# Two-layer mLSTM and mixture-of-experts decoder: last layer on 256 of 272 columns in two token tiles, output squares summed by GpSimd

## Chip, cores and metric

One core of a Trainium2 chip (trn2) runs the whole computation in one launch. The metric is the device time of that launch in microseconds (us); lower is better. Names of engines: PE is TensorE, PEld its weight loads, DVE VectorE, ACT ScalarE, POOL GpSimd, SP SyncE, which issues all DMAs here.

## What is computed

A decoder trunk of two layers on 256 tokens of width 1024. 16 learned meta tokens are put in front, so 272 positions run through both layers; they are dropped at the end:

```python
def reference(x, meta_tokens, ..., norm_final):
    h = jnp.concatenate([meta, x], axis=1)            # 16 + 256 positions
    for l in range(DEPTH):                            # DEPTH = 2
        h = h + hybrid_mixer(rmsnorm(h, norm_mix[l]), ...)
        h = h + hier_moe(rmsnorm(h, norm_ffn[l]), ...)
    return rmsnorm(h, norm_final)[:, N_META:]         # N_META = 16
```

`hybrid_mixer` makes q, k, v, gates and four convolution streams by one input projection, runs four heads of a causal mLSTM (keys 128 wide, values 256 wide) beside a gated causal convolution of width 3, and ends in one output projection. `hier_moe` routes every position to one of 4 groups and to 2 of its 4 experts (16 experts in all, SwiGLU, 256 wide). Positions meet only in the mixer: a position reads keys and values of the earlier ones, and two earlier positions in the convolution.

## The kernel before

Activations lie transposed in SBUF: `h_t` is 128 partitions x 8 blocks of the width x 272 positions. Each large product is split into f16 parts (high and low), so one dense weight tile of 128 x 1024 costs 8 steps of three matmuls each (`three`, L1385, called by `dense_step`, L1390):

```python
def dense_step(n, k, rhi, rlo):
    cols = slice(k * P, (k + 1) * P)
    slot = n % RING
    return three(acc[n % 2][:, 0:T], w_hi[:, slot, cols], w_lo[:, slot, cols], rhi[:, k, :], rlo[:, k, :],
                 k == 0, k == KT - 1)
```

with T = 272. A layer has 64 such tiles: 14 for each head (q, k, two of v, two each of the mLSTM gate GM, of CX, CC, CB and GC, the convolution's streams), then 8 of the output projection. SP loads a tile into a ring of 7 (`raw`), ACT makes its high part (L583), DVE its low part (L855), PE waits for `lo_done`.

**Mixer.** Between the dense tiles of a head PE does, in a fixed order written out by hand, transposes of v (L1666), the scores (L1674, three key blocks of 128, 128 and 16 keys, each against the queries from its own start on), the numerators (L1683: query tiles t = 0, 1, 2, each over key blocks s = 0 to t), and transposes of the normalised heads (L1690, three tiles of 128, 128 and 16 positions in each of two banks). At the start of a layer `decay_arguments` (L1409) transposes a floor row, DVE copies it (`a_col`, L1118), and ACT makes the decays (L606).

**Output projection.** For each output tile m, DVE adds it into `h_t` (L1216), ACT squares the new tile into `norm_buf[:, m]` (`square_h`, L731), and PE runs `turn_h` (L1422) one tile later. For each of three token tiles (`TILE_AT`, starts 0, 128, 144) it does a router product (L1427, 128x20), a product of the squares with a column of 1/1024 that sums them over the width (L1434, 128x1), after a wait for the ACT square of that tile, and a transpose of `h_t` (L1445). All are f32 and the profile shows router and square products as two passes. ACT and DVE then split the transposes into f16 parts (`tokens_hi` L740, `tokens_low` L1204).

**Routing and experts.** DVE ranks the experts of each token (L1253 to L1324), PE counts places (L1721, L1725), DVE makes 0/1 placing matrices `pick` (L927, L934), 64 slots an expert. Four rounds ("quads") of 4 experts follow. PE gathers tokens into slots (`gather_k` L1485, first half of the first quad L1742), five parts for each of 8 width blocks: two high, three low (the third tile has its high and low part in one); then gate and up products (L1559), hidden transposes (L1530), down products (L1543), `slots_back` (L1510, L1518), and `combine` (L1452), in which four matmuls for each of 8 blocks return the slots to 272 positions and DVE adds them (L1005). ACT and DVE split the down weights (L651, L922). In the last quad the mean squares for the next norm (L1381) are laced in. Expert weights are loaded as their buffers come free (SP L457, L467). At the very end ACT makes the scale (L588, L590), DVE the normalised blocks (L888), and SP stores eight of them (L524), positions 16 on. GpSimd masks decays (L562) and takes one power for each head (L567), a 128x3 tile; in between it is free.

The code knows `FIRST`, the first position that a layer needs, as a list of zeros; where it isn't zero, `TILE_AT` gives tiles of 128 from there on.

Of the kernel before, what the change touches and what calls it, by code (L numbers as in the profile page):

```python
# [62 lines left out]
FIRST = [0] * DEPTH  # L63
# [7 lines left out]

X_SCALE = 8.0
# [24 lines left out]
DENSE = HEADS * PER_HEAD + KT  # L97
RING = 7
# [62 lines left out]
def build(nc, h_in, params, norm_final, dense_w, moe_w, out):  # L161
    with ExitStack() as ctx:
# [35 lines left out]
        a_col = sb("a_col", [P, TT, GROWS])  # L198
# [123 lines left out]
        sq_tok_ready = sem("sq_tok_ready")  # L322
        ms_tok_ready = sem("ms_tok_ready")
# [205 lines left out]
        def _(pool):  # L529
# [27 lines left out]
            for l in range(DEPTH):  # L557
                for i, h in enumerate(DECAY_ORDER):
                    pool.wait_ge(decay_ready, (l * HEADS + i + 1) * TT)
                    for s in range(TT):  # L560
                        at, w = CAUSAL_AT[s], T_SIZE[s]
                        pool.affine_select(out=decay[:, h, at:at + w], in_=decay[:, h, at:at + w], compare_op=ALU.is_ge,  # L562
                                           fill=0.0, base=0, pattern=[[1, w]], channel_multiplier=-1)\
                            .then_inc(decay_masked, 1)
                for h in range(HEADS):
                    pool.wait_ge(var_ready, l * HEADS + h + 1)
                    pool.tensor_tensor(stat[:, 4, :], stat[:, 3, :], half[:, :], ALU.pow).then_inc(pow_ready, 1)  # L567
# [3 lines left out]
        def _(act):  # L571
# [13 lines left out]
            def rms(i):  # L585

                act.wait_ge(ms_ready, i + 1)
                act.activation(rstd[:, :], misc[:, 0:T], ACT.Ln, bias=eps[:, 0:1]).then_inc(ln_ready, 1)  # L588
                act.wait_ge(ln_ready, i + 1)
                act.activation(rstd[:, :], rstd[:, :], ACT.Exp, scale=-0.5).then_inc(rstd_ready, 1)  # L590
# [18 lines left out]
            def head(l, h):  # L609
# [3 lines left out]
                for i in range(PER_HEAD):  # L613
# [9 lines left out]
                    if i == CC0:  # L623
                        act.wait_ge(num_ready, hd + 1)
                        for t in range(TT):
                            act.activation(hm[:, t, :], num[:, t, 0:DV], ACT.Square,
                                           accum_out=ssq[:, t:t + 1]).then_inc(ssq_ready, 1)
                        act.activation(den[:, :], num[:, :, DV], ACT.Copy).then_inc(ssq_ready, 1)
                    if i == CB0:
                        act.wait_ge(f_ready, hd + 1)  # L630
                        for t in range(TT):
                            act.activation(hm[:, t, :], num[:, t, 0:DV], ACT.Copy,  # L632
                                           scale=stat[:, 5, t:t + 1]).then_inc(hm_ready, 1)
                    if i in (GM0, GM0 + 1, CX0, CX0 + 1, GC0, GC0 + 1):
# [7 lines left out]
                        act.activation(dst[:, i % 2, :], acc[i % 2][:, 0:T], func, scale=UNSCALE)\  # L642
# [22 lines left out]
            def spill_rounds(l, first, last):  # L665

                with act.Fori(first, last) as rd:
                    with act.Fori(0, QUADS) as q:
# [28 lines left out]
                        for k in range(KT):  # L697
                            ins = act.activation(norm_buf[:, k, :], h_t[:, k, :], ACT.Square)
# [11 lines left out]
            for l in range(DEPTH):  # L710
# [17 lines left out]
                def square_h(k):  # L728

                    act.wait_ge(h_mixed, l * KT + k + 1)  # L730
                    act.activation(norm_buf[:, k, :], h_t[:, k, :], ACT.Square).then_inc(sq_tok_ready, 1)  # L731
# [77 lines left out]
                for k in range(KT):  # L809
                    act.wait_ge(h_added, ((l + 1) * QUADS - 1) * KT + k + 1)  # L810
                    act.activation(norm_buf[:, k, :], h_t[:, k, :], ACT.Square).then_inc(sq_ready, 1)
# [12 lines left out]
        def _(dve):  # L824
# [54 lines left out]
            def norm(i, gain, l=None):  # L879
# [7 lines left out]
                for k in range(KT):  # L887
                    dve.scalar_tensor_tensor(norm_buf[:, k, :], h_t[:, k, :], gain[:, k:k + 1], rstd[:, :],  # L888
# [92 lines left out]
            def take_back():  # L981

                return dve.tensor_copy(back[:, :, :],
                                       misc_h[:, BACK_AT:BACK_AT + 2 * T].rearrange("p (a t) -> p a t", a=2))
# [19 lines left out]
            def add_expert(m):  # L1004
                return dve.tensor_tensor(h_t[:, m, :], num[:, (m + 2) % 3, 0:T], h_t[:, m, :], ALU.add)  # L1005

            def spill_rounds(l, first, last):

                with dve.Fori(first, last) as rd:
                    with dve.Fori(0, QUADS) as q:  # L1010
# [21 lines left out]
                        take_back().then_inc(spill_step, 1)  # L1032
# [22 lines left out]
                        for m in range(KT):  # L1055
                            spill_wait(dve, it, 31 + 2 * m)
                            dve.tensor_tensor(h_t[:, m, :], num[:, 0, 0:T], h_t[:, m, :], ALU.add)\
# [3 lines left out]
            for l in range(DEPTH):  # L1061
                norm(l, prm(l, C_MIX, C_MIX + KT), l)


                def evacuate(h, i):

                    dve.wait_ge(tiles_done, l * DENSE + h * PER_HEAD + i + 1)
                    dst = {Q: q_t[:, :], K: k_t[:, 0:T], V0: v_t[:, 0, 0:T], V0 + 1: v_t[:, 1, 0:T]}[i]
                    dve.tensor_scalar(dst, acc[i % 2][:, 0:T], UNSCALE, None, ALU.mult).then_inc(qkv_ready, 1)
# [31 lines left out]
                for h in range(HEADS):  # L1101
# [3 lines left out]
                    for i in range(PER_HEAD):  # L1105
# [5 lines left out]
                        b, ct = acc[i % 2][:, 0:T], i % 2  # L1111
# [4 lines left out]
                        if i == V0 + 1 and h == 0:  # L1116
                            dve.wait_ge(a_col_ps, l + 1)
                            dve.tensor_copy(a_col[:, :, :],  # L1118
                                            misc[:, 0:TP].rearrange("p (t g) -> p t g", t=TT)[:, :, 0:GROWS])\
                               .then_inc(a_col_ready, 1)  # L1120
                        if i == scores_at(h) + 1:
# [3 lines left out]
                            for s in range(TT):  # L1125
                                at, w = CAUSAL_AT[s], CAUSAL_W[s]
# [727 lines left out]
```

## Time and profile before

| | |
|---|---|
| median of 3 runs | 746.09 us |
| lowest and highest | 744.25 and 748.53 us |
| the profiled execution's own time | 748.47 us |
| its span in the profile | 746.4 us |
| instructions | 13223 |
| granted TensorE clock over the span | 0.971 |

The profile shows one execution, with times from its span's start. Shares of busy time are averages over stages; what an edit is worth is read from the chain that ended last and from the idle time in front of each instruction. A matmul's shown duration holds its pipeline and overlaps the next; what it costs in a stream is the distance between starts. Where a row gives busy times by stretch, its columns are: stretch, its length, busy us (instructions) of PE, PEld, DVE, ACT and POOL, the granted TensorE clock, the DMA share, and GB/s. Layer 0 takes about 0 to 373 us, layer 1 the rest: dense tiles of heads to 567, output projection to 603, routing to 614, the quads to 736, the last norm to the end.

### The profile page before, as it was taken

How to read it: one execution, taken by the hardware profiler on the slowest of the kernel's cores; microseconds unless marked ns; L12 is line 12 of the kernel's file. 1: busy time of each engine (PE TensorE's matmuls, PEld its weight loads, DVE VectorE, ACT ScalarE, POOL GpSimd, SP SyncE). 2: the span in 40 equal slices, each digit the busy share in tenths (PEclk: the TensorE clock that was granted, in tenths of full speed). 3: DMA queues.
4: the chain of work that ended last, by engine and by line, in shares of the span. 5: the costliest groups of instructions: out<-in, count | busy, mean ns of one | idle time of the engine just before them, and what ended most of it. 6: DMA issues, size and time to landing. Idle time of an engine off the chain costs nothing.

```text
span 746.4 us, 13223 instructions
## 1 busy us (share of the span) xinstructions
PE 705.8 (95%) x5374; PEld 504.1 (68%) x5374; DVE 458.4 (61%) x844; ACT 335.7 (45%) x581; POOL 16.9 (2%) x53
## 2 busy tenths in 40 slices
PE   8999999999997999999769999999999979999984
PEld 5788888888786464554447888888888954554533
DVE  6757466573744676767557674846656356767754
ACT  6464344444512572563636434434436134563642
POOL 2100000000000000000001000000000000000000
PEclk8999999999998999999989999999999989999997
DMA  8448849384420599996514495884835009999911
GB/s 301 148 139 315 303 161 392 104 324 149 144 83 1 184 408 409 409 408 258 179 59 133 153 381 180 305 304 149 292 108 188 12 1 346 409 408 409 405 52 57
DMA packets 48160, 171.15 MB, mean 229 GB/s; under 512 B 5472, under 2 KB 6496, under 8 KB 48096
## 3 DMA queue, kind: packets, MB, share of 16 engines
q1 hardware_dynamic: 48096, 170.26, 61.6%
q8 instruction: 45, 0.74, 0.4%
q14 instruction: 19, 0.16, 0.1%
HBM read 169.19 MB, written 1.05 MB: 228 GB/s over the span
## 4 chain that ended last, share of the span: by engine, by line
PE 85%; DVE 8%; ACT 4%; issue 2%; DVEq 0%; POOL 0%; ACTq 0%; POOLq 0%
PE acc L1386 15%; PE acc L1559 15%; PE acc L1387 15%; PE acc L1388 15%; PE num L1452 4%; PE num L1683 3%; PE num L1543 3%; DVE raw L922 3%; PE misc L1381 2%; PE acc L1543 2%; PE misc L1434 1%; PE misc L1427 1%; PE b_s L1485 1%; PE b_t L1485 1%; ACT norm_buf L651 1%
## 5 line engine op out<-in xcount | busy, mean ns | idle before, releaser
L1386 PE MATMUL acc<-x_parts,w_hi 128*128 128x272 f16 x896 | 250.7, 280 | 0.3
L1388 PE MATMUL acc<-x_parts,w_lo 128*128 128x272 f16 x896 | 250.4, 280 | 0.0
L1387 PE MATMUL acc<-x_parts,w_hi 128*128 128x272 f16 x896 | 250.4, 280 | 0.0
L855 DVE SCALAR_TENSOR_TENSOR w_lo<-raw,w_hi 128x1024 f16<-128x1024 f32 x128 | 154.6, 1219 | 38.5 <-ACT w_hi L583 38.4
L583 ACT ACTIVATE w_hi<-raw 128x1024 f16<-128x1024 f32 x128 | 130.0, 1053 | 30.3 <-DMA raw<-dense_w 30.2
L1559 PE MATMUL acc<-m_raw,x_parts 128*64 128x512 f32 x512 | 113.8, 596 | 0.0
L1386 PEld LDWEIGHTS acc<-x_parts,w_hi 128*128 128x128 f16 x896 | 88.1, 98 | 22.8 <-issue 6.6
L1388 PEld LDWEIGHTS acc<-x_parts,w_lo 128*128 128x128 f16 x896 | 87.8, 98 | 16.3
L1387 PEld LDWEIGHTS acc<-x_parts,w_hi 128*128 128x128 f16 x896 | 87.7, 98 | 15.4
L1559 PEld LDWEIGHTS acc<-m_raw,x_parts 128*64 128x64 f32 x512 | 35.1, 137 | 66.2 <-issue 65.4
L1005 DVE TENSOR_TENSOR h_t<-num,h_t 128x272 f32<-128x272 f32 x64 | 26.8, 439 | 23.4 <-PE num L1452 22.7
L922 DVE SCALAR_TENSOR_TENSOR raw<-raw,norm_buf 128x1024 f16<-128x1024 f32 x32 | 37.7, 1220 | 4.7 <-ACT norm_buf L651 4.7
L1386 PE MATMUL acc<-y_hi,w_hi 128*128 128x272 f16 x128 | 36.4, 284 | 1.1 <-issue 1.1
L922 DVE SCALAR_TENSOR_TENSOR w_lo<-m_raw,w_hi 128x1024 f16<-128x1024 f32 x32 | 37.0, 1217 | 0.0
L1388 PE MATMUL acc<-y_hi,w_lo 128*128 128x272 f16 x128 | 36.3, 284 | 0.0
L1387 PE MATMUL acc<-y_lo,w_hi 128*128 128x272 f16 x128 | 36.3, 284 | 0.0
L1134 DVE SCALAR_TENSOR_TENSOR u<-acc,scratch 128x272 f32<-128x272 f32 x16 | 7.0, 438 | 46.9 <-PE acc L1388 46.9
L1452 PE MATMUL num<-v_flat,y_hi 128*128 128x272 f16 x128 | 32.2, 288 | 3.3 <-DVE y_lo L1001 2.5
L632 ACT ACTIVATE v_flat<-num,stat 128x256 f32<-128x256 f32 x24 | 9.6, 471 | 56.2 <-DVE stat L1172 56.2
L781 ACT ACTIVATE sig_m<-acc,slot_gate 128x256 f32<-128x256 f32 x16 | 7.6, 473 | 58.8 <-PE acc L1559 58.8
L1452 PE MATMUL num<-v_flat,y_lo 128*128 128x272 f16 x128 | 31.9, 286 | 0.0
L651 ACT ACTIVATE norm_buf<-raw 128x1024 f16<-128x1024 f32 x32 | 31.9, 1047 | 0.0
(250 smaller groups left out, 904.0 us busy)
## 6 DMA issues: line engine op xcount, KB each, us to landing
m_raw<-moe_w SPq DMA_DIRECT2D x160, 512.0 KB, 10.4
raw<-dense_w SPq DMA_DIRECT2D x128, 512.0 KB, 4.6
raw<-moe_w SPq DMA_DIRECT2D x32, 512.0 KB, 15.1
h_t<-h_in SPq DMA_DIRECT2D x4, 272.0 KB, 3.7
out_t<-norm_buf SPq DMA_DIRECT2D x8, 128.0 KB, 2.0
prm_all<-params SPq DMA_DIRECT2D x1, 293.0 KB, 5.4
fin_gain<-norm_final SPq DMA_DIRECT2D x1, 4.0 KB, 4.0
```

What stands on the lines that cost most here:

```text
L583: act.activation(w_hi[:, slot, :], raw[:, raw_slot(n), :], ACT.Copy, scale=W_SCALE).then_inc(hi_done, 1)
L651: act.activation(down_hi[p][:, i, :], down_slot(p, i), ACT.Copy, scale=W_SCALE)\
L855: dve.scalar_tensor_tensor(w_lo[:, slot, :], raw[:, raw_slot(n), :], W_SCALE, w_hi[:, slot, :], ALU.mult, ALU.subtract).then_inc(lo_done, 1)
L922: dve.scalar_tensor_tensor(down_lo[p][:, i, :], down_slot(p, i), W_SCALE, down_hi[p][:, i, :], ALU.mult, ALU.subtract).then_inc(down_split, 1)
L1005: return dve.tensor_tensor(h_t[:, m, :], num[:, (m + 2) % 3, 0:T], h_t[:, m, :], ALU.add)
L1386: pe.matmul(dst, hi, rhi, start=first, stop=False)
L1387: pe.matmul(dst, hi, rlo, start=False, stop=False)
L1388: return pe.matmul(dst, lo, rhi, start=False, stop=last)
L1452: mm = pe.matmul(num[:, (m + 2) % 3, 0:T], part[:, p, m * P:(m + 1) * P], back[:, p, :], start=(p == 0 and part is ys_hi), stop=(p == 1 an ...
L1543: mm = pe.matmul(y_ps(p, dh)[rows, :], hid_part[:, p, f, rows], w[:, f * 2 + e, dh * 512:(dh + 1) * 512], start=(f == 0 and part == 0), st ...
L1559: mm = pe.matmul(acc[p][e * SLOTS:(e + 1) * SLOTS, :], xg[:, k, at:at + SLOTS], gu_slot(p, kp * 2 + e)[:, k % 2 * 512:(k % 2 + 1) * 512], ...
L1683: mm = pe.matmul(num[:, t, 0:DV + 1], s_w[0:T_SIZE[s], s, t * P:(t + 1) * P], v_n[0:T_SIZE[s], s, :], start=(s == 0), stop=(s == t))
```

## The change

`FIRST` becomes 0 for layer 0 and 16 for layer 1. From it come the columns and tiles of everything in layer 1:

```diff
-FIRST = [0] * DEPTH
+FIRST = [0] * (DEPTH - 1) + [N_META]
 TILE_AT = [R_START if first == 0 else list(range(first, T, P)) for first in FIRST]
+Q_TILES = [(T_START, T_SIZE) if first == 0 else (TILE_AT[l], [P] * len(TILE_AT[l])) for l, first in enumerate(FIRST)]
+def wanted(l, i):
+    if i in (K, V0, V0 + 1):
+        return slice(0, T)
+    if i in (CX0, CX0 + 1, CC0, CC0 + 1):
+        return slice(max(FIRST[l] - (CONV_K - 1), 0), T)
+    return slice(FIRST[l], T)
+def kept(l):
+    return slice(FIRST[l], T)
+def normed(i):
+    return slice(0 if i < DEPTH else N_META, T)
+def causal(l, s):
+    first = max(FIRST[l], T_START[s])
+    return slice(first, T), slice(CAUSAL_AT[s] + first - T_START[s], CAUSAL_AT[s] + CAUSAL_W[s])
```

So layer 1 has token tiles at 16 and 144, which makes the existing branches for fewer than three tiles take effect (four parts in `gather_k`, no `place_low`, fewer ranks). `dense_step` uses `wanted`, with `kept` columns for the output projection:

```diff
+                at = wanted(l, n % PER_HEAD if n < HEADS * PER_HEAD else None)
+                return three(acc[n % 2][:, at], w_hi[:, slot, cols], w_lo[:, slot, cols], rhi[:, k, at], rlo[:, k, at],
...
-                for t in range(TT):
-                    mm = pe.transpose(misc[:, t * P:(t + 1) * P], a_floor[:, t * P:(t + 1) * P], ident[:, :])
+                blocks = [t * P for t in range(TT)] + (Q_TILES[l][0] if FIRST[l] else [])
+                for i, at in enumerate(blocks):
+                    mm = pe.transpose(misc[:, i * GROWS:(i + 1) * GROWS], a_floor[0:GROWS, at:at + P],
+                                      ident[0:GROWS, 0:GROWS])
...
-                            for t in range(TT):
-                                for s in range(t + 1):
+                            for t, at in enumerate(Q_TILES[l][0]):
+                                key_blocks = [s for s in range(TT) if T_START[s] < at + P and T_START[s] < T]
+                                for s in key_blocks:
...
-                                for t in range(TT):
-                                    mm = pe.transpose(bank[:, t * P:t * P + T_SIZE[t]],
+                                for t, (at, n) in enumerate(zip(*Q_TILES[l])):
+                                    mm = pe.transpose(bank[:, at:at + n], hm[0:n, t, v * P:(v + 1) * P], ident[0:n, 0:n])
```

The scores use `causal`; the evacuations, sigmoids, convolution, gating, `h_t` updates, squares, `take_back` and `combine` take `wanted` or `kept` columns; the last norm (L1381, L588, L590, L888) takes 256. With five transposed blocks, the copy into `a_col` has 180 columns in layer 1 where it had 108.

In both layers the squares are summed on GpSimd before PE sees them:

```diff
+                for k in range(1, KT - 1):
+                    pool.wait_ge(sq_tok_ready, l * KT + k + 1)
+                    if k > 1:
+                        pool.wait_ge(sq_summed, l * (KT - 2) + k - 1)
+                    pool.tensor_tensor(norm_buf[:, 0, kept(l)], norm_buf[:, 0, kept(l)], norm_buf[:, k, kept(l)], ALU.add)\
+                        .then_inc(sq_summed, 1)
...
-                pe.wait_ge(sq_tok_ready, l * KT + k + 1)
-                for t, at in enumerate(TILE_AT[l]):
-                    mm = pe.matmul(misc[:, MS_AT + t:MS_AT + t + 1], norm_buf[:, k, at:at + P], mean[:, 0:1],
-                                   start=False, stop=(k == KT - 1), skip_group_check=True)
                 if k == KT - 1:
+                    pe.wait_ge(sq_summed, (l + 1) * (KT - 2))
+                    for t, at in enumerate(TILE_AT[l]):
+                        pe.matmul(misc[:, MS_AT + t:MS_AT + t + 1], norm_buf[:, 0, at:at + P], mean[:, 0:1],
+                                  start=False, stop=False, skip_group_check=True)
+                    pe.wait_ge(sq_tok_ready, (l + 1) * KT)
+                    for t, at in enumerate(TILE_AT[l]):
+                        mm = pe.matmul(misc[:, MS_AT + t:MS_AT + t + 1], norm_buf[:, KT - 1, at:at + P], mean[:, 0:1],
+                                       start=False, stop=True, skip_group_check=True)
```

## Rows read from the trace of the kernel before

**Rows 1.** The page: the chain that ended last, by engine

```profile
PE 85%; DVE 8%; ACT 4%; issue 2%; DVEq 0%; POOL 0%; ACTq 0%; POOLq 0%
```

**Rows 2.** Busy times by stretch: layer 1's output projection, and its routing

```profile
571.00:601.00 30.00, 29.89 (x265) 26.69 (x263) 11.18 (x17) 7.88 (x15) 0.00 (x0) 1.00 0.17 54
...
606.00:611.00 5.00, 3.65 (x26) 2.67 (x27) 4.25 (x22) 0.04 (x1) 0.00 (x0) 0.52 0.00 0
```

**Rows 3.** Timeline of PE, layer 1, head 0, around five dense tiles

```profile
412.80 2.96 PE L1683 MATMUL num<-v_n,s_w 128*128 128x257 f32 x12
415.70 0.29 PE L1386 MATMUL acc<-x_parts,w_hi 128*128 128x272 f16 x1
...
429.61 0.55 PE L1690 MATMUL b_s<-ident,v_flat 128*128 128x128 f32 x3
430.08 0.60 PE L1690 MATMUL b_t<-ident,v_flat 128*128 128x128 f32 x3
430.62 0.29 PE L1386 MATMUL acc<-x_parts,w_hi 128*128 128x272 f16 x1
```

**Rows 4.** The chain, one quad's end: gather, slots_back, combine

```profile
692.07 1.06 ACT norm_buf L651
...
695.57 1.49 PE acc L1543 x12
...
698.25 1.09 PE b_t L1485 x10
699.34 0.28 PE misc L1510 x12
699.62 0.36 PE misc L1518 x6
...
701.51 2.49 PE num L1452 x20
```

**Rows 5.** Timeline of PE, layer 1, head 1: value transposes and scores

```profile
447.31 0.82 PE L1666 MATMUL num<-ident,v_flat 128*128 128x128 f32 x6
447.96 1.00 PE L1674 MATMUL b_s<-norm_buf,k_t 128*128 128x272 f32 x6
```

**Rows 6.** The chain in the output projection of layer 1: one turn_h, then the last

```profile
581.68 0.58 PE misc L1427 x6
582.26 0.65 PE misc L1434 x6
582.91 0.38 PE num L1445 x3
...
602.27 0.67 PE misc L1434 x6
```

**Rows 7.** Timeline of ACT: squares of tiles 1, 6 and 7 of layer 1

```profile
574.14 0.43 ACT L731 ACTIVATE norm_buf<-h_t 128x272 f32<-128x272 f32 x1
...
595.28 0.43 ACT L731 ACTIVATE norm_buf<-h_t 128x272 f32<-128x272 f32 x1 [3.37 <-DVE h_t L1216]
...
601.40 0.43 ACT L731 ACTIVATE norm_buf<-h_t 128x272 f32<-128x272 f32 x1 [1.05 <-DVE h_t L1216]
```

**Rows 8.** Groups of POOL instructions, by form

```profile
L567 POOL TENSOR_TENSOR stat<-stat,half 128x3 f32<-128x3 f32 x8 | 6.8, 852 | 299.3 <-DVE stat L1162 299.3
L562 POOL TENSOR_SCALAR_AFFINE_SELECT norm_buf<-norm_buf 128x128 f32<-128x128 f32 x16 | 4.4, 293 | 240.9 <-ACT norm_buf L606 240.3
```

**Rows 9.** Timeline in the routing of layer 1

```profile
605.15 0.65 DVE L1267 TENSOR_REDUCE scratch<-scratch 128x60 f32<-128x480 f16 x1
...
609.44 0.63 PE L1742 MATMUL acc<-scratch,w_lo 128*128 128x256 f16 x2
```

**Rows 10.** Chain and timeline at the end: last split of down weights, stores

```profile
721.68 1.06 ACT norm_buf L651
...
740.06 4.38 SPq L524 DMA_DIRECT2D out_t<-norm_buf  x8
```

**Rows 11.** Busy times by stretch, behind the last expert loads

```profile
710.00:720.00 10.00, 10.00 (x58) 3.63 (x56) 4.72 (x7) 3.22 (x5) 0.00 (x0) 1.00 0.14 57
```

More of the change, by code:

```diff
@@ L585, in rms @@
             def rms(i):
+                cols = normed(i)
                 act.wait_ge(ms_ready, i + 1)
-                act.activation(rstd[:, :], misc[:, 0:T], ACT.Ln, bias=eps[:, 0:1]).then_inc(ln_ready, 1)
+                act.activation(rstd[:, cols], misc[:, cols], ACT.Ln, bias=eps[:, 0:1]).then_inc(ln_ready, 1)
                 act.wait_ge(ln_ready, i + 1)
-                act.activation(rstd[:, :], rstd[:, :], ACT.Exp, scale=-0.5).then_inc(rstd_ready, 1)
+                act.activation(rstd[:, cols], rstd[:, cols], ACT.Exp, scale=-0.5).then_inc(rstd_ready, 1)
             def norm_hi(l):
@@ L697, in spill_rounds @@
                         for k in range(KT):
-                            ins = act.activation(norm_buf[:, k, :], h_t[:, k, :], ACT.Square)
+                            ins = act.activation(norm_buf[:, k, normed(l + 1)], h_t[:, k, normed(l + 1)], ACT.Square)
                         ins.then_inc(spill_step, 1)
@@ L730, in square_h @@
                     act.wait_ge(h_mixed, l * KT + k + 1)
-                    act.activation(norm_buf[:, k, :], h_t[:, k, :], ACT.Square).then_inc(sq_tok_ready, 1)
+                    act.activation(norm_buf[:, k, kept(l)], h_t[:, k, kept(l)], ACT.Square).then_inc(sq_tok_ready, 1)
                 def tokens_hi(piece, t):
@@ L1117, in _ @@
                             dve.wait_ge(a_col_ps, l + 1)
-                            dve.tensor_copy(a_col[:, :, :],
-                                            misc[:, 0:TP].rearrange("p (t g) -> p t g", t=TT)[:, :, 0:GROWS])\
+                            blocks = TT + (q_tiles if floor_at else 0)
+                            dve.tensor_copy(a_col[:, 0:blocks, :],
+                                            misc[:, 0:blocks * GROWS].rearrange("p (t g) -> p t g", t=blocks))\
                                .then_inc(a_col_ready, 1)
@@ L1380, in mean_square @@
                 pe.wait_ge(sq_ready, i * KT + k + 1)
-                mm = pe.matmul(misc[:, 0:T], mean[:, :], norm_buf[:, k, :], start=(k == 0), stop=(k == KT - 1))
+                mm = pe.matmul(misc[:, normed(i)], mean[:, :], norm_buf[:, k, normed(i)], start=(k == 0), stop=(k == KT - 1))
                 if k == KT - 1:
@@ L1448, in turn_h, with combine_pair @@
                         mm.then_inc(h_turned, 1)
-            def combine_pair(m, p):
+            def combine_pair(l, m, p):
                 for part in (ys_hi, ys_lo):
-                    mm = pe.matmul(num[:, (m + 2) % 3, 0:T], part[:, p, m * P:(m + 1) * P], back[:, p, :],
+                    mm = pe.matmul(num[:, (m + 2) % 3, kept(l)], part[:, p, m * P:(m + 1) * P], back[:, p, kept(l)],
                                    start=(p == 0 and part is ys_hi), stop=(p == 1 and part is ys_lo))
@@ L1608, in spill_rounds @@
                                 for part in (ys_hi, ys_lo):
-                                    mm = pe.matmul(num[:, 0, 0:T], part[:, p, bass.ds(m * P, P)], back[:, p, :],
+                                    mm = pe.matmul(num[:, 0, kept(l)], part[:, p, bass.ds(m * P, P)], back[:, p, kept(l)],
                                                    start=(p == 0 and part is ys_hi), stop=(p == 1 and part is ys_lo))
@@ L1613, in spill_rounds @@
                         for k in range(KT):
-                            mm = pe.matmul(misc[:, 0:T], mean[:, :], norm_buf[:, k, :], start=(k == 0),
+                            mm = pe.matmul(misc[:, normed(l + 1)], mean[:, :], norm_buf[:, k, normed(l + 1)], start=(k == 0),
                                            stop=(k == KT - 1))
```

126 lines of the change are left out of this document (67 added, 59 removed).

## The prediction

> **What bounds the kernel now.** I read four views in this order. First the page's chain that ended last: 85% of it is PE, 8% DVE, 4% ACT [rows 1]. So work taken off PE is time, if PE doesn't then wait for something else. Second, the busy times by stretch: in layer 1's output projection PE is busy 29.89 of 30.0 us at full clock, DVE 11, ACT 8, GpSimd 0 [rows 2]. The routing that follows is the opposite: PE 3.65 of 5 us, granted clock 0.52, and DVE's small operations carry it [rows 2]. Third, the timeline of PE in a head: five dense tiles (120 matmuls) run from 415.70 to 429.61 without a gap, 115.9 ns from start to start for 272 columns [rows 3]. Fourth, the chain through a quad, where PE, then ACT and DVE (splitting down weights), then PE again take turns [rows 4].
>
> **The price of 16 columns.** It shows in the trace: ten gather matmuls of the same form as the dense ones (f16, 128 rows, 128 weight columns, a load each), but 256 columns, take 1.09 us, 109 ns each [rows 4]. 115.9 - 109.0 = 6.9 ns for 16 columns, 0.43 ns a column. The page "TensorE: Matmul & The Clock Gate" of the Trainium skill, section "Back-to-back issue gap", speaks against this: it gives a sustained spacing of 81 ns at 128 columns and 131 ns at 512, 0.13 ns a column, which would be 2 ns for 16 columns. By that page of the Trainium skill the dense term below would be an estimated 2.5 us. The rows decide here, as they hold both widths in this kernel; a spacing that ignores columns is the first rival.
>
> **1. Dense tiles of layer 1.** Of 14 tiles a head, seven (q, GM, CB, GC) lose 16 columns, four (CX, CC) lose 14, three (k, v) lose none. With the eight of the output projection that is 36 tiles x 24 = 864 matmuls x 6.9 ns = 5.96 us, and 16 x 24 = 384 x 6.0 ns = 2.3 us. **8.3 us.**
>
> **2. Mixer products of layer 1.** Numerators: 12 passes from 412.80 to 415.70, 0.242 us each [rows 3]; query tiles 16 and 144 need 2 and 3 key blocks instead of 1, 2, 3, so two passes go in each of four heads: 1.9 us. Head transposes: 1.01 us for four tiles of 128 and two of 16 (429.61 to 430.62) [rows 3]; a full one costs 0.65/6 = 0.108 us [rows 5], so the two small ones hold between 0.22 us (as cheap as full ones) and 0.58 us (all the rest). I take 0.4 as the middle: 1.6 us over four heads (0.9 to 2.3). Scores: at least 0.83 us for 432 columns in two passes, some 0.98 ns a column and pass [rows 5]; 16 x 2 x 4 x 0.98 ns = 0.1 us. **3.6 us**, all on the chain, since PE has no gap there.
>
> **3. Output projection.** One `turn_h` is 0.58 (router), 0.65 (squares), 0.38 us (transposes) [rows 6], eight to a layer. Squares: 48 passes a layer become 12 in layer 0 and 8 in layer 1, at 0.65/6 = 0.108 us: 3.9 and 4.3 us. At the last tile this adds work behind the router product (12 passes for 6 in layer 0, 8 for 6 in layer 1); that is in the sum. Router in layer 1: 48 passes to 32 at 0.097: 1.55 us. Transposes: 24 to 16 at 0.127, of which the last stands beside the routing: 0.9 us. **10.7 us.** PE no longer stops for the ACT square of each tile; I give that nothing, as PE had 0.11 us idle in all there [rows 2].
>
> **4. The adds on GpSimd.** Six in a layer, each waiting for a square and the add before it. What they delay is PE's wait ahead of the last square products. Square 6 starts at 595.28 and takes 0.43, and PE comes to the last square products at 602.27 [rows 6, 7]: the sixth add has 6.6 us, and from square 1 (574.14 + 0.43) all six have 27.7 us, 4.6 each; some 6 us of PE work leaves this stretch in layer 1, so 3.6 each. The nearest rows of GpSimd, the only ones: 293 ns for one input of 128x128, thus at least 0.6 us for 272 columns, and 852 ns for a power of 128x3 [rows 8]. The lower end is 0.6 us. The upper is an add that costs per element as that power does (0.28 us), 77 us. I take 0.6 to 1.5 us: an add is nearer to the select than to a power. Cost **0**, covered by dense tiles 5 to 7; without cover it would be that add alone. GpSimd's own queue is free: its masks and powers are done before. The "GPSIMD Engine Reference" of the Trainium skill, section "Engine selection", says to leave elementwise adds to VectorE, as GpSimd is about twice as slow at two inputs, and its section "Key points" that the two share SBUF interfaces. By that rule the change puts the adds on the wrong engine; it would change the time only where the cover is short, which is the last rival. A DVE split that is held up by some 0.6 us has DVE's 19 idle us in the stretch [rows 2].
>
> **5. Routing of layer 1.** Two tiles for three shorten DVE's ranking: the reduce of 480 elements takes 0.65 us [rows 9]; a third less saves 0.16, the other three long ones about as much together, the short ones 0.1: 0.4 us. Place counting 0.1. In the first gather half two of six matmuls of the low part go at half clock, twice 0.109 each (two of them last 0.63 with their pipeline [rows 9], granted clock 0.52 [rows 2]), before ACT may start: 0.4. The other half 20 to 16 at 0.109: 0.44. `slots_back` (18 to 12 matmuls): a third of 0.28 + 0.36 [rows 4], 0.2. The third placing, `place_low` and the third `tokens_low` leave DVE, beside PE's work. **1.6 us.**
>
> **6. Three quad changes.** On the chain stand the second gather half (20 to 16: 0.44), `slots_back` 0.2, and the combine, 28 matmuls x 6.9 ns = 0.2: 0.85 us each. The first gather half also shrinks by 0.44 but gains nothing: it runs beside ACT's and DVE's split of down weights (692.07 to 695.57), which ends later [rows 4]. **2.5 us.** The loads don't take it back: the DMAs run full until about 710 and fall to a share of 0.14 behind it, while the last down tiles are wanted at 721.7 [rows 10, 11], 11 us of slack of which this eats 2.5 to 3.
>
> **7. The end.** The last combine 0.2, 16 passes of f32 mean squares at 16 x 0.98 ns 0.25, one add, square, Ln, Exp and first normalising step 0.1. DVE's seven later steps gain nothing: SP's eight stores take 4.38 us to issue [rows 10], and they set the end. **0.55 us.** Against it, `a_col` with 180 columns for 108: +0.1 us, as DVE feeds ACT's decays there.
>
> **Sum.** 8.3 + 3.6 + 10.7 + 1.6 + 2.5 + 0.55 - 0.1 = 27.15 us. The profiled execution's own time is 748.47 (span 746.4 and 2.07 around it); it would become 721.3. It lies 2.4 us over the median of 746.09, by nothing that the change touches, so I forecast 746.09 - 27.2 = **718.9 us.**
>
> **Rivals.**
> *Spacing set by weight loads, not columns.* If a dense matmul stays at 115.9 ns, terms 1 and the combine's 0.9 us go: 746.1 - 27.15 + 9.2 = 728.1. By the slope of the Trainium skill's "TensorE: Matmul & The Clock Gate", section "Back-to-back issue gap", it would be an estimated 725. For it: each matmul has its load, and the loads overlap. Against: the 109 ns at 256 columns [rows 4]. 6%.
> *The freed PE waits.* In the shorter output projection, dense tiles could catch up with ACT's and DVE's token splits, which share an order with the evacuation of the last tile. Half of term 3 lost: 724.2. For it: PE's wait ahead of the last router product exists already. Against: DVE and ACT are busy 11 and 8 of 30 us [rows 2]. 6%.
> *Loads bind the quads of layer 1.* Terms 5 and 6 lost: 723.0. Against: 11 us of slack. 3%.
> *GpSimd's adds become the bound, and it is slower than before.* Place: PE's wait ahead of the last square products, in both layers, with the logits' scale, the whole routing behind it. It begins to cost at 3.6 to 4 us an add, and eats the whole gain of 27 us, 13.6 a layer, at about (22 + 13.6)/6 = 6 us an add. For it: 852 ns for three elements. At 10 us an add: 60 - 22 to 24 = 37 us a layer, 746.1 - 27 + 74 = 793 us. Against: 293 ns for 128 columns. 2%.
> Left for what I don't see: 3%; my forecast 80%.
>
> **Numbers.** The unknowns inside the forecast: transposes -0.7 to +0.7, routing ±0.6, columns of 258 and edges between groups ±1, the median of three such runs about ±1.5: 716 to 722. To hold the time 8 times in 10 it reaches to the two middling rivals: 715 to 724.5. A difference under about 0.5% (3.7 us) can't be told from none by such runs. Faster by more takes the forecast, the first three rivals (18 us at least) and most of the rest: 0.97; same 0.01; slower 0.02.
>
> **What would show it.** Right: five tiles' stretch at 109 ns a matmul in layer 1 for 256 columns and 110 for 258, 115.9 in layer 0; ten numerator passes; `turn_h` at about 1.0 us in the middle in layer 0 and 0.65 in layer 1; GpSimd rows under 1.5 us with PE not waiting for them; quads 0.85 us shorter in layer 1 than in layer 0; DMA still full in layer 1's quads. Wrong: dense starts still 115 ns apart, PE idle "<- POOL" ahead of L1434's successor, PE idle behind a DMA in the quads, or a layer 0 that isn't 4 us shorter.

## The result, and the profile after

**711.6 us** (711.19 to 711.77, four runs) for 746.17 us (744.25 to 748.53, four runs beside them): a ratio of 0.9534, interval 0.9507 to 0.9562. The change takes 34.6 us; the forecast was 27.2 (718.9, range 715 to 724.5). The sign and most mechanisms held, but the gain is a quarter larger than forecast and the time lies under the range. Two later pairings of the same kernels gave 32.1 and 33.0 us (e4, e12). The profiled execution after took 711.19 us, its span is 709.4, its granted clock 0.984 (before 0.971).

The page's chain by engine hardly moves [rows 1]:

```profile
PE 84%; DVE 9%; ACT 5%; issue 2%; DVEq 0%; POOL 0%; ACTq 0%; POOLq 0%
```

Busy times by stretch after: layer 1's output projection up to its last tile, and its first gather (columns as in rows 2).

```profile
545.00:568.00 23.00, 23.00 (x215) 20.94 (x213) 12.03 (x18) 8.67 (x15) 6.20 (x6) 1.00 0.23 70
...
575.00:580.00 5.00, 4.36 (x20) 2.84 (x21) 2.08 (x12) 1.74 (x5) 0.00 (x0) 0.50 0.00 0
```

PE is still without a gap in the projection, and GpSimd has its six adds there [rows 2]. The gather still goes at a granted clock of 0.50, the lower level (1.2 GHz).

Timeline of PE after, layer 1, head 0, around the same five dense tiles [rows 3]:

```profile
399.48 2.53 PE L1744 MATMUL num<-v_n,s_w 128*128 128x257 f32 x10
401.94 0.28 PE L1439 MATMUL acc<-x_parts,w_hi 128*128 128x258 f16 x1
...
415.09 0.38 PE L1751 MATMUL b_s<-ident,v_flat 128*128 128x128 f32 x2
415.31 0.38 PE L1751 MATMUL b_t<-ident,v_flat 128*128 128x128 f32 x2
415.53 0.27 PE L1439 MATMUL acc<-x_parts,w_hi 128*128 128x256 f16 x1
```

Numerators now take 2.46 us from start to start (2.90 before), 120 dense matmuls 13.15 us (13.91), 109.6 ns each on a mix of 256 and 258 columns, and the transposes 0.44 us (1.01).

The chain after, layer 1: `turn_h` of tile 6, then the last tile [rows 6].

```profile
567.28 0.36 PE misc L1483 x4
567.63 0.15 PE b_s L1505
...
569.72 0.62 PE misc L1483 x4
570.34 0.43 PE misc L1492 x4
570.77 0.46 PE misc L1496 x4
```

In the middle a `turn_h` is a router product and transposes; squares stand at the end alone, four passes for the sum (L1492) and four for the last square (L1496).

The chain after, one quad's end in layer 1 [rows 4]:

```profile
659.00 2.37 DVE raw L966 x2
...
661.42 1.49 PE acc L1603 x12
662.90 0.98 PE b_s L1545 x8
663.88 0.87 PE b_t L1545 x8
```

Eight gather matmuls take 0.87 us, 109 ns each as before, where ten took 1.09. The first half (b_s) again gains nothing that counts, as DVE's split ends last ahead of the down product.

Groups of POOL instructions after, by form [rows 8], and below them its timeline in layer 0:

```profile
L608 POOL TENSOR_TENSOR norm_buf<-norm_buf 128x272 f32<-128x272 f32 x6 | 6.4, 1060 | 28.5 <-ACT norm_buf L775 28.5
L608 POOL TENSOR_TENSOR norm_buf<-norm_buf 128x256 f32<-128x256 f32 x6 | 6.2, 1033 | 24.9 <-ACT norm_buf L775 24.9
```

```profile
215.55 1.21 POOL L608 TENSOR_TENSOR norm_buf<-norm_buf 128x272 f32<-128x272 f32 x1 [2.52 <-ACT norm_buf L775]
...
222.90 0.76 POOL L608 TENSOR_TENSOR norm_buf<-norm_buf 128x272 f32<-128x272 f32 x1 [2.86 <-ACT norm_buf L775]
```

An add of 272 columns takes 0.76 or 1.21 us. GpSimd waits for every square, 0.69 us at the least and 2 us or more in all but the second add of a layer, and no wait of PE on these adds is in the profile.

**Where the time went.** The chain cuts the span into stretches at instructions that both kernels have. Us, from profiled executions; the last column is the forecast's share for the change.

| stretch | before | again (e1) | after | after − before | forecast |
|---|---|---|---|---|---|
| start to first numerators of layer 0 | 45.93 | 44.81 | 43.43 | −2.50 | 0 |
| to its last square products | 190.97 | 189.30 | 185.27 | −5.70 | −3.9 |
| to its first expert product | 12.01 | 12.01 | 12.74 | +0.73 | 0 |
| to the last mean square's end | 124.41 | 124.35 | 122.79 | −1.62 | 0 |
| **layer boundary, to first numerators of layer 1** | 39.65 | 39.59 | 35.41 | **−4.24** | +0.1 |
| to its last square products | 189.30 | 189.30 | 171.13 | −18.17 | −18.65 |
| to its first expert product | 12.01 | 12.01 | 11.27 | −0.74 | −1.6 |
| to the end | 132.12 | 131.94 | 127.36 | −4.76 | −3.05 |
| span | 746.4 | 743.3 | 709.4 | −37.0 | −27.1 |

The costed stretch of layer 1 came out to half a microsecond, and part of that half lies in the row above it, which holds the first dense tiles of layer 1 (e3, with the narrower columns alone, has 39.32 us there for 39.59 in e1). What the forecast lacks stands in rows to which it gave nothing or too little: the boundary between the layers, and stretches in which the granted clock was low.

The chain at that boundary, before:

```profile
372.59 0.73 PE misc L1381 x2
373.32 5.64 issue
378.96 3.53 PE acc L1420 x16
...
389.33 0.49 DVE sig_m L1073
```

and after:

```profile
363.50 0.73 PE misc L1434 x2
364.23 1.22 issue
365.45 2.05 PE acc L1476 x16
367.50 0.22 PE misc L1439
367.72 1.89 issue
...
376.24 0.49 DVE sig_m L1124
```

"issue" is time in which PE waited for nothing that the profile shows. Before, it stood 5.64 us behind the last mean square, and the sixteen passes of `keep_clock` behind it then ran at the low clock (3.53 us); after, it stood 1.22 and 1.89 us, and the passes took 2.05 us at the high one. In this place the program jumps over the overflow rounds (`spill_rounds`), which these inputs don't need. From the last mean square to the same DVE step of layer 1 (`sig_m`): 16.0 us before, 12.0 after. The idle time does have an instruction to it, which isn't counted as busy: PE's own branch. Its rows in layer 0, before and after (length in ns, shortest, median and longest; start):

```profile
L1781 PEldq COMPARE_BRANCH  x1: 4792/4792/4792, 374.1 to 374.1; - x1
```

```profile
L1840 PEldq COMPARE_BRANCH  x1: 368/368/368, 365.0 to 365.0; - x1
```

### The profile page after: what moved, and what is told of

Same layout as the page of the kernel before. It is cut to its first block, busy times and chain, and to the rows that moved or that the text cites. A ratio compares the mean times of both kernels' runs of the same rounds, so it can differ in the third digit from the quotient of the medians.

```text
span 709.4 us, 12869 instructions
## 1 busy us (share of the span) xinstructions
PE 669.4 (94%) x5200; PEld 481.9 (68%) x5200; DVE 450.2 (63%) x832; ACT 330.9 (47%) x566; POOL 28.8 (4%) x65
## 4 chain that ended last, share of the span: by engine, by line
PE 84%; DVE 9%; ACT 5%; issue 2%; DVEq 0%; POOL 0%; ACTq 0%; POOLq 0%
PE acc L1619 16%; PE acc L1439 15%; PE acc L1441 15%; PE acc L1440 15%; PE num L1512 4%; PE num L1603 3%; PE num L1744 3%; DVE raw L966 3%; PE acc L1603 2%; DVE w_lo L899 1%; PE misc L1434 1%; PE b_s L1545 1%; ACT norm_buf L695 1%; PE misc L1483 1%; PE b_t L1545 1%
## 5 line engine op out<-in xcount | busy, mean ns | idle before, releaser
L1439 PE MATMUL acc<-x_parts,w_hi 128*128 128x272 f16 (+2 forms) x896 | 248.1, 277 | 0.7 <-ACT sig_m L686 0.6
L1441 PE MATMUL acc<-x_parts,w_lo 128*128 128x272 f16 (+2 forms) x896 | 247.8, 277 | 0.0
L1440 PE MATMUL acc<-x_parts,w_hi 128*128 128x272 f16 (+2 forms) x896 | 247.8, 277 | 0.0
L625 ACT ACTIVATE w_hi<-raw 128x1024 f16<-128x1024 f32 x128 | 130.0, 1052 | 34.7 <-DMA raw<-dense_w 34.6
L1049 DVE TENSOR_TENSOR h_t<-num,h_t 128x272 f32<-128x272 f32 (+1 forms) x64 | 26.2, 430 | 17.7 <-PE num L1512 17.1
L1439 PE MATMUL acc<-y_hi,w_hi 128*128 128x272 f16 (+1 forms) x128 | 35.3, 276 | 1.1 <-issue 1.1
L1441 PE MATMUL acc<-y_hi,w_lo 128*128 128x272 f16 (+1 forms) x128 | 35.3, 276 | 0.0
L1440 PE MATMUL acc<-y_lo,w_hi 128*128 128x272 f16 (+1 forms) x128 | 35.3, 276 | 0.0
L1187 DVE SCALAR_TENSOR_TENSOR u<-acc,scratch 128x272 f32<-128x272 f32 (+1 forms) x16 | 6.9, 430 | 44.1 <-PE acc L1441 44.1
L1512 PE MATMUL num<-v_flat,y_hi 128*128 128x272 f16 (+1 forms) x128 | 30.2, 277 | 3.3 <-DVE y_lo L1045 2.5
L695 ACT ACTIVATE w_hi<-m_raw 128x1024 f16<-128x1024 f32 x32 | 31.1, 1055 | 0.0
```

The lines of the kernel that those rows point to most:

```text
L625: act.activation(w_hi[:, slot, :], raw[:, raw_slot(n), :], ACT.Copy, scale=W_SCALE).then_inc(hi_done, 1)
L695: act.activation(down_hi[p][:, i, :], down_slot(p, i), ACT.Copy, scale=W_SCALE)\
L1049: return dve.tensor_tensor(h_t[:, m, kept(l)], num[:, (m + 2) % 3, kept(l)], h_t[:, m, kept(l)], ALU.add)
L1439: pe.matmul(dst, hi, rhi, start=first, stop=False)
L1440: pe.matmul(dst, hi, rlo, start=False, stop=False)
L1441: return pe.matmul(dst, lo, rhi, start=False, stop=last)
```

## The experiments

Two theories for the 7.3 us between forecast and result. **J (jump):** the time behind the jump depends on where PE's instructions lie in the program; the change removes 72 of them ahead of it (5536 before, 5464 after). **C (clock):** the low-clock stretches of before (also at 14 to 20, 211 to 214, 364 to 369 and 730 to 733 us in its profiled execution) fall by chance, and after happened to have fewer. Each kernel was compared with the kernel before on its own chip.

**The parts alone, and both ends again.** e1 is before unchanged, e4 after unchanged.

> The kernel before, unchanged, once more. Theory A (the gap between the forecast and the result lies in things that belong to the code: where PE's instructions lie, and how it idles between layers): the profile again shows PE idle for about 5.6 us at the layer boundary with no releaser, a half clock on the 16 keep-clock passes behind it (3.5 us), and the time is within 0.3% of the kernel before. Theory B (chance: the clock fell in other places in that one execution): the idle time at the boundary or the low-clock stretches near 14, 212 and 731 us come out otherwise in this execution, by some us.

> The change with FIRST all zero: only the squares summed by GpSimd (and the packed floor transposes), in both layers, all 272 columns. By the forecast's rows: 48 square passes become 12 in each layer, 2 x 36 x 0.108 = 7.8 us less, 738.4 us (ratio 0.990). Theory A: where the boundary's idle time also shrinks (PE's code of layer 0 is 36 matmuls shorter), 4 us more, 734 (0.984). Rival (square waits of PE also went): more than 8 us less in the two output projections themselves.

```diff
-FIRST = [0] * (DEPTH - 1) + [N_META]
+FIRST = [0] * DEPTH
```

> The change without the GpSimd sums: PE multiplies the squares of every tile as before, so layer 0's PE code is that of before but for smaller floor transposes. By the forecast's terms: 27.15 less layer 0's 3.9 and, of layer 1's 4.3 us, all but the 1.7 us of a third fewer passes: 20.7 us, 725.5 us (0.972). Theory A: the 5.6 us at the layer boundary stay, as the code ahead of it is the same length. If the time is under 722, columns were under-priced, or the boundary's stall shrank for another reason.

```diff
-                for k in range(1, KT - 1):
-                    pool.wait_ge(sq_tok_ready, l * KT + k + 1)
...
+                pe.wait_ge(sq_tok_ready, l * KT + k + 1)
+                for t, at in enumerate(TILE_AT[l]):
+                    mm = pe.matmul(misc[:, MS_AT + t:MS_AT + t + 1], norm_buf[:, k, at:at + P], mean[:, 0:1],
+                                   start=False, stop=(k == KT - 1), skip_group_check=True)
```

> The changed kernel unchanged, once more. Theory A: again 1.2 and 1.9 us idle at the boundary and full clock there, 711.2 to 711.8 us. Theory B: the low-clock stretches lie elsewhere, and the time spreads by 2 us or more as the kernel before does.

| | us | ratio to before | interval |
|---|---|---|---|
| e1 | 744.50 | 0.9986 | 0.9970 to 1.0001 |
| e2 | 732.49 | 0.9830 | 0.9802 to 0.9859 |
| e3 | 724.49 | 0.9715 | 0.9685 to 0.9745 |
| e4 | 713.95 | 0.9570 | 0.9547 to 0.9593 |

Before stood at 746.02 beside them. The sums alone bring 13.5 us (734 us was expected, 4 of its 12 us less for the boundary), the columns alone 21.5 (725.5 expected); together 32.1, so the two add up to within 3 us. e4 missed its expectation of 711.2 to 711.8: its five runs lie between 712.07 and 714.42, a spread of 2.3 us, as C had it. The idle time went with the sums: 1.22 and 1.96 us in e2, 1.21 and 1.88 in e4, but 5.68 in e3 and 5.59 again in e1. It is a property of the code (J), and it comes with the removed square products, not with the columns. C holds too, in part: in e1 the dip at 211 us is gone. e2 against e1 gives the sums' price without dips: to layer 0's last squares 185.26 us for 189.30, 4.04 a layer for 3.9 forecast.

**Moving the jump.** No work that runs is changed here; only code in the skipped rounds is made longer or shorter.

> The kernel before; the only edit is in the overflow code of layer 0, which no position reaches with these inputs: 16 of its 32 gate and up products are left out, so that the branch over it lands 64 instructions nearer, and no executed instruction differs. Placement theory (PE's code is fetched in blocks of 256 instructions, and a jump that lands beyond the next block waits for the fetch): by the instruction numbers the target moves from the second block behind the branch into the next one, so PE's idle time at the layer boundary falls from 5.6 to some 1.2 us plus at most 1.9 us a little later, the boundary is 3.5 to 4.5 us shorter, and the time is about 742 us (ratio 0.995). Rival (the idle time hangs on the work done before it, the squares' products or what DVE and ACT do): still 5.6 us, 746 us.

```diff
-                            for kp in range(KP):
+                            for kp in range(KP if l else KP // 2):
```

> The changed kernel with 18 f32 products more in layer 0's overflow code, which isn't executed: the jump becomes 72 instructions longer and its target lies two blocks behind the branch, as in the kernel before. Placement theory: 5.6 us idle at the boundary again, half clock on the keep-clock passes behind it, 4 to 4.7 us more than the changed kernel (716 to 718 us, ratio 0.960 to 0.963). Rival: 1.2 and 1.9 us as in the changed kernel, 712 to 714 us.

```diff
+                            if l == 0:
+                                for _ in range(9):
+                                    pe.matmul(b_s[:, 0:P], mean[:, :], mean[:, :], start=True, stop=True, skip_group_check=True)
```

> The changed kernel with layer 0's overflow code (not executed) 112 instructions shorter, by leaving out 7 of its 8 blocks of gate and up products. Placement theory: the target stays in the next block but at its offset 98, not 210, so the next block's edge comes 112 instructions later and is fetched by then: the 1.9 us idle time behind the first gate product goes, and 1 to 2 us with it, 710 to 712 us (ratio 0.952 to 0.955). Rival: the 1.9 us are a wait for data; nothing changes.

```diff
-                        for p in range(2):
-                            for kp in range(KP):
+                        for p in range(2 if l else 1):
+                            for kp in range(KP if l else 1):
```

The chains at the boundary, of e5, e6 and e7 in this order:

```profile
373.41 1.22 issue
374.63 1.83 PE acc L1420 x14
376.46 2.83 issue
379.29 0.80 PE acc L1420 x2
...
389.31 0.49 DVE sig_m L1073
```

```profile
364.25 5.72 issue
369.97 3.44 PE acc L1476 x16
...
380.11 0.49 DVE sig_m L1124
```

```profile
365.27 1.22 issue
366.49 2.05 PE acc L1476 x16
...
375.25 0.49 DVE sig_m L1124
```

The positions in the compiled program, counted in blocks of 256 PE instructions. The traces hold only what is executed; they show the differences between the jumps' places (5536, 5464 and, in e9, 5588 instructions of PE ahead), and the edits give those between the targets (64, 72 and 112 instructions), but the absolute places rest on the compiled program alone, which no trace shows:

```
kernel          jump at (block, place)   target (block, place)   idle
before, e1, e3  21, 208                  23, 26                  5.6
e6              21, 136                  23, 26                  5.7
e5              21, 208                  22, 218                 1.2 + 2.8
after, e2, e4   21, 136                  22, 210                 1.2 + 1.9
e7              21, 136                  22, 98                  1.2
```

A target two blocks on costs 5.6 us, one in the next block 1.2. The length of the jump alone doesn't decide: it is 330 instructions both in before and in after. A second wait follows where the target lies within 50 instructions of that block's end: it comes 36 executed PE instructions behind the jump in after and 28 in e5, which is place 246 in both. PE's branch in e6:

```profile
L1843 PEldq COMPARE_BRANCH  x1: 4869/4869/4869, 365.0 to 365.0; - x1
```

In time, e6 gives 716.79 (ratio 0.9626, 0.9600 to 0.9651; 716 to 718 was expected), and its boundary is back at 15.9 us, 4 more than after. e7 gives 709.63 (0.9531, 0.9506 to 0.9556; 710 to 712 was expected), with a boundary of 10.0 us, 2 less. Both boundaries are as J said. The Trainium skill ("Runtime: NRT & Kernel Launch", section "Instruction fetch mechanics") says that instructions are fetched in blocks of 256, and that a jump to a target outside the two blocks at hand forces a fetch that the engine has to wait for; the traces agree, with 5.6 us of idle time against 1.2, and a branch of 4.8 us against 0.37. No run shows the fetch itself.

e5 missed: 744.87 us (0.9994, 0.9968 to 1.0021) where about 742 was expected. The idle time did shrink, but the second wait came inside `keep_clock`, and the chain then shows the dense matmuls 0.23 us long instead of 0.12: the granted clock fell there, and the boundary still took 15.9 us. So in this execution idle time of 4.1 us instead of 5.6 bought nothing, as the clock fell behind it all the same. It was the second slowest of e5's ten (748.51 us); the fastest took 739.63, 3.3 us less than any of the kernel before beside it, so the saving may well show in some. Only this one has a trace.

**GpSimd's cover.** Does PE start to wait where the forecast said, from 3.6 us a square?

> The changed kernel with every GpSimd add made four times in a row (three into a tile that is free there, each waited for, then the real one): some 4.4 us for each square instead of 1.06. Forecast's cover (6.6 us behind the last square but one, 3.6 to 4.6 us a square in the queue): PE waits at most about 1 us a layer ahead of the last square products, so within 2 us of the changed kernel, 712 to 716 us. Rival (the adds disturb VectorE by their shared SBUF access, or are not covered): 12 us or more a layer is added to the stretch, 725 us and more.

```diff
+                    for r in range(3):
+                        pool.tensor_tensor(a_floor[:, kept(l)], norm_buf[:, 0, kept(l)], norm_buf[:, k, kept(l)], ALU.add)\
+                            .then_inc(spare_step, 1)
+                        pool.wait_ge(spare_step, l * 3 * (KT - 2) + (k - 1) * 3 + r + 1)
```

The added operations go into a spare buffer. 719.06 us (0.9662, 0.9634 to 0.9689), and its span is 715.4 us for 709.4 of after, where 712 to 716 us, 2 us more at most, was expected. The waits of PE in e8 (total, times, longest):

```profile
PE misc L1497 <- POOL norm_buf L613: 4.4, 2, 3.4
```

In layer 1 the four operations of a square take 4.7 us for the first, 4.0 for the next two and 3.1 for the last three, with 0.14 between squares, while router products stand 3.24 us apart in after (558.88 and 562.11). So the queue falls behind over the first three, doesn't catch up, and PE waits 3.4 us in layer 1 and 1.0 in layer 0. The stretch to the last squares grew by 1.2 us in layer 0 and 3.9 in layer 1. The mechanism is the fourth rival's. From the first add to the end of the sixth it is 22.7 us in layer 1 (553.06 to 575.80) and 23.9 in layer 0; less PE's wait, that leaves a cover of 19.3 and 22.9 us, an estimated 3.2 and 3.8 us an add, where the forecast had 3.6 and 4.6.

> The changed kernel with the six adds of squares of each layer on VectorE, each one tile later (tile 6's just ahead of the last evacuation), GpSimd idle. Theory: VectorE waits for PE through most of the stretch, so 0.44 us adds are hidden as well; within 1 us of the changed kernel, 711 to 714 us. Rival by the Trainium skill's rule that GpSimd is the wrong engine for adds: 1 us or more faster. Counter-rival: the add ahead of the last evacuation delays it by 0.1 to 0.4 us a layer.

```diff
-                    pool.tensor_tensor(norm_buf[:, 0, kept(l)], norm_buf[:, 0, kept(l)], norm_buf[:, k, kept(l)], ALU.add)\
+                    dve.tensor_tensor(norm_buf[:, 0, mine], norm_buf[:, 0, mine], norm_buf[:, k, mine], ALU.add)\
```

With the adds on DVE (0.43 us each): 714.47 (0.9581, 0.9558 to 0.9604) beside 712.91 for after on the same chip (e12: 0.9556, 0.9534 to 0.9579). It lies 0.5 us over its expected range of 711 to 714, but the intervals overlap, and the stretch to the last squares is the same in both layers (185.27 and 171.12 us). Either engine can carry these adds.

**The clock in the routing.** PE idles while DVE ranks, and the gather then starts at the low clock. e9 puts throw-away products of f16 identity there in both layers (46 ahead of the wait for `sel`, 16 ahead of the one for `pick`), e10 in layer 1 only; e12 is after, a third time.

> The changed kernel with f16 products of two constant tiles, into a PSUM bank that is free there, while PE waits in the routing of both layers: 46 before the wait for the selection, 16 before the wait for the placing matrix, at some 60 ns each. Theory C (the routing gains less than forecast because PE's idle time drops its clock to half for the gathers behind it): granted clock 1.0 through the gathers, 20 + 4 matmuls in layer 0 and 16 + 8 in layer 1 at 0.11 instead of 0.21 us, 2.2 us less in each. Placement theory: the 124 instructions of layer 0 put the branch at the start of a block and its target 78 into the next one, so the 1.9 us idle time behind the jump goes: 1 to 2 us. Together 5 to 6.5 us less than the changed kernel, 706 to 708 us (ratio 0.947 to 0.950). Rival: the filling delays the counting by more than it wins, or the clock falls all the same: no gain or a loss of 1 to 2 us.

```diff
+                for _ in range(46):
+                    pe.matmul(acc[1][:, 0:P], ident_h[:, :], ident_h[:, :], start=True, stop=True, skip_group_check=True)
                 pe.wait_ge(sel_ready, l + 1)
...
+                for _ in range(16):
+                    pe.matmul(acc[1][:, 0:P], ident_h[:, :], ident_h[:, :], start=True, stop=True, skip_group_check=True)
                 high, low = token_parts(l)
```

> The same filling in layer 1 alone; layer 0 and the layer boundary are those of the changed kernel. Theory C: 2.2 us less than the changed kernel, all of it in the gathers of layer 1; the boundary keeps 1.2 and 1.9 us idle. Rival: nothing.

> The changed kernel unchanged, as the measure for the other three on the same chip: 711 to 714.5 us, with 1.2 and 1.9 us idle at the boundary and half clock in both routings.

The chain through layer 1's first gather, e12:

```profile
576.95 1.03 PE acc L1801 x4
577.98 0.85 PE misc L1801 x4
578.83 0.87 PE acc L1801 x4
579.72 0.85 ACT x_parts L705 x2
580.71 1.83 PE b_s L1545 x8
```

and e9:

```profile
572.23 0.61 PE acc L1807 x4
572.84 0.44 PE misc L1807 x4
573.27 0.45 PE acc L1807 x4
573.75 0.85 ACT x_parts L705 x2
574.73 1.03 PE b_s L1545 x8
```

| stretch, us | e12 | e10 | e9 |
|---|---|---|---|
| layer 0, last squares to first expert product | 11.95 | 12.02 | 11.56 |
| to the last mean square | 124.30 | 124.35 | 122.79 |
| boundary | 35.59 | 35.48 | 33.46 |
| layer 1, last squares to first expert product | 11.18 | 9.10 | 9.11 |
| to the end | 127.69 | 129.45 | 129.36 |
| time, median of 5 | 712.91 | 712.68 | 708.48 |

The filling does what it was for in layer 1: the gather runs at the high clock and the stretch is 2.1 us shorter. But e10 is no faster than e12 (0.9554, 0.9532 to 0.9576), where 2.2 us less was expected. Its chain at the end shows who took it back:

```profile
694.62 0.70 PE misc L1434 x2
695.32 0.68 PE num L1512 x4
695.99 0.85 PE misc L1434 x2
```

A mean square of two passes takes 0.85 us where after takes 0.43: the granted clock over 694 to 700 us was 0.72, in e12 over the like stretch 1.00. Both filled kernels have this in their profiled execution, none of the unfilled kernels with both parts of the change has it. That the filling is what moved the low clock there is not shown beyond these two executions: before, e1 and e5 have such a stretch too. Layer 0's fill brought 0.4 us where 2.2 was expected: the clock fell in spite of it, the 46 products took 4.09 us, and the counting of places began 5.3 us behind the last squares instead of 4.1 in e12. e9 is faster for another reason as well: its added instructions move the target of the jump to block 23, place 78, and the jump to block 22, place 4, one block apart and far from an edge, so that the boundary costs 2.1 us less, as in e7. e9 at 708.48 us (0.9508, 0.9484 to 0.9533; 706 to 708 was expected) has the lowest time of the study, better than both before and after; its interval overlaps that of e7.

## Why the prediction was wrong

**What held.** Term 1: matmuls of 256 columns stand 109 ns apart and those of 258 110; the first rival is out. The Trainium skill's "TensorE: Matmul & The Clock Gate", section "Back-to-back issue gap", gives a slope of 0.13 ns a column for a stream of weight loads and matmuls; here it is 0.43, and the measurement decides. Term 2: numerators 0.44 us a head (0.48 forecast), transposes 0.57 (0.4, inside 0.22 to 0.58). Terms 1 to 3 together: 18.17 us in layer 1 and 0.27 ahead of its first numerators for 18.65, and 4.04 in layer 0 for 3.9. Term 4: nothing; the sixth add of layer 0 ends at 223.66 and PE reaches its product at 228.04, 4.4 us later. The adds took 0.76 to 1.21 us, inside 0.6 to 1.5. What the Trainium skill's "GPSIMD Engine Reference", section "Engine selection", says, about twice DVE's time for two inputs, fits the shorter adds (0.76 us against 0.43 in e11) and not the longer ones (1.21). Term 6: three quads 2.76 us shorter for 2.7 (2.5 and the 0.2 of the first `slots_back` from term 5); PE waits for no DMA there.

**The step that failed: the sum.** It treated PE's time between the layers as untouched, and all time at the low clock as a constant of the base. Its 5.64 us of "issue" behind the last mean square could be seen in the chain before, had no priced cause, and was carried over. It hung on the place of a jump's target among PE's instructions. Removing square products, costed as run time alone, moved that place: of the boundary's 4.24 us, 3.9 are the jump's (39.27 us in e6 against 35.41), the rest mostly narrower columns. Shown by e6 and e7, which move only the target and give the 4 us back or take 2 more. With the jump alone the forecast would have been 715.0, at the very edge of its range; the rest of the miss is low-clock stretches, below, less what terms 5 and 7 had too much.

**Sizes.** Term 5 was too large, 0.74 us (0.83 in e12) for 1.4 without `slots_back`. DVE's ranking and the counting gave 0.76 (0.5 forecast), the low-part gather 0.44 (0.4). But behind it eight b_s and eight b_t passes took 2.70 us in e12, where ten and ten took 2.34 before: the low clock reached further into them, +0.36 instead of the −0.44 priced. e10, with the high clock there, is 2.1 us shorter still. Term 7 was too large as well: from the last quad's second gate-and-up products to the first normalised blocks, e2 (272 columns) takes 23.73 us and after 23.57, neither with a dip, 0.16 us instead of 0.55.

**The base.** The structural differences of the stretches (4.04 + 18.17 + 0.74 + 2.76 + 0.16 + 4.24) make 30.1 us. The rest is low-clock stretches: in the profiled pair 2.5 us at the start and 1.67 at 211 us, which e1 has smaller or not at all, 1.62 in layer 0's last quad, and some 1.8 in the last quad's mean squares, 7.6 us in all. Against them stand the 0.73 us that layer 0's routing took longer, which are of the same kind: its first ten b_s passes took 1.72 us in after and 1.25 in before and in e12, the same kernel as after, whose routing took 11.95 us. So 6.9 us are the clock's in the profiled pair. That pair lies 37.0 us apart and the medians 34.6, so some 4.5 us of them stay in the medians (2.0 beside e4, 2.9 beside e12). The execution's 2.4 us over the median was rightly set aside as chance, but the median itself held more of the same. Over all runs the mean granted clock of before lies between 0.971 and 0.982, that of after between 0.979 and 0.984 in its fourteen.

**Open.** Whether the change itself removes those dips. The one in layer 0's last quad is in all four profiled executions of kernels with a square product per tile (before, e1, e3, e5), in one (e12) of the eight with sums and without filling (e2, after, e4, e6, e7, e8, e11, e12), and in e10. The one at 211 us is in three of those four and in none of the ten kernels with sums. That goes with the change, but e12 is the same kernel as after, so that it is no rule. Why the clock falls there was not settled, so the larger part of the miss has a place but no shown cause.

## What to carry to other kernels

Before you call a stretch untouched, look for "issue" idle time in it: if a jump over unused code is near, its price depends on how many instructions lie ahead of it and in it, so that an edit far away moves it. The branch's own length in the trace (4.8 us or 0.37) tells which case it is. A term that rests on work at the low clock should be priced with the low clock staying or moving, as idle time that is saved in one place came back as slow matmuls in the next (e5, e10). A spacing read from two widths in the same kernel was good to a few per cent over 1200 matmuls.

## What the runs showed of the hardware

- A jump of PE to a target two blocks of 256 instructions on: 5.6 us of idle time (before, e1, e3, e6); to the next block: 1.2 us, and 1.9 or 2.8 us more where it lands 46 or 38 instructions ahead of that block's end (after, e5). The places of the blocks are counted, not seen in a trace.
- A GpSimd add of two 128x272 f32 operands: 1.21 us for the first four of layer 0, 0.76 for the last two; on DVE 0.43.
- Filling PE's idle time in one stage kept the gather at the high clock and gained 2.1 us there, and 1.8 us were lost some 117 us later, with the granted clock at 0.72 where it was 1.00 in e12 without the filling. That the one causes the other is not shown.
